# Block 1's attention: values as the stationary operand, heads in pairs on two halves of the array

### What does this kernel compute?

```python
N_HEADS, HEAD_DIM, N_KV, Q_BLOCK, SEQ = 16, 64, 4, 128, 512
...
p_c = masked_softmax(s_c, c_end[None, :] <= tpos[:, None])
o_c = jnp.einsum('bgrqn,bgnd->bgrqd', p_c.astype(dt), v_c)
...
p_s = masked_softmax(s_s, m_s[:, :, None])
o_s = jnp.einsum('bgrqk,bgqkd->bgrqd', p_s.astype(dt), vs_g)
...
p_w = masked_softmax(s_w, m_w)
o_w = jnp.einsum('bgrqk,bgkd->bgrqd', p_w.astype(dt), vw)
return gb[..., 0:1] * o_c + gb[..., 1:2] * o_s + gb[..., 2:3] * o_w
```

### Which lines change?

Rounds now go through two heads of a pair in turn (head_and_tile). Softmax and gate factors are multiplied into the probabilities before they are transposed: two ScalarE copies with a per-row scale for each round, and one VectorE product for each head's compressed rows. The compressed probabilities of a head's four tiles are packed in one 128x128 block, transposed once instead of four times. Products with values have 64 columns of values stationary and 128 query columns moving; the two heads of a pair write the two halves of the partitions of one PSUM bank, by column tiles of the array (tile_position). All three branches accumulate there, already feature-major, so that VectorE's combination and the turning of the heads on TensorE fall away. VectorE copies the second branch's transposed blocks from PSUM, ScalarE the first's. In TensorE's round the scores and the values (of the pair that is complete, every other round) stand ahead of the transposes.

```diff
+        def head_and_tile(n):
+
+            return n // 8 * 2 + n % 2, n % 8 // 2
...
-        PC = region(TT * P).rearrange("p (q n) -> p q n", q=TT)
-        PCT = region(2 * S).rearrange("p (b n) -> p b n", b=2)
-        VC_T = region(NKV * DH)
-        O_TOK = region(2 * S).rearrange("p (b q n) -> p b q n", b=2, q=TT)
+        PC_ROWS = region(2 * TT * NC2).rearrange("p (h n) -> p h n", h=2)
+        PC = PC_ROWS.rearrange("p h (q n) -> p h q n", q=TT)
+        PCT = region(2 * P).rearrange("p (b n) -> p b n", b=2)
+        VC_T = region(TT * NKV * DH).rearrange("p (q f) -> p q f", q=TT)
+        ROWS_3 = region(2 * S).rearrange("p (j n) -> p j n", j=2)
+
+        def probabilities(n, j):
+
+            return tmp[:, 2 * (n % 3) + j] if n % 3 < 2 else ROWS_3[:, j]
...
                 def exps(n):
-                    b, kw = n % 2, (n % 4 + 1) * P
+                    b, kw = n % 2, (head_and_tile(n)[1] + 1) * P
                     a.wait_ge(neg_ready, n + 1)
-                    if n >= 2:
-                        a.wait_ge(tr_done, n - 1)
-                    if n >= 4:
-                        a.wait_ge(combined, n - 3)
+                    if n >= 3:
+                        a.wait_ge(tr_done, n - 2)
                     for j in range(2):
-                        a.activation(by_tile(tmp[:, 2 * b + j, 0:kw]), score_branches(n)[:, j], ACT.Exp, bias=MX[:, b, j:j + 1],
+                        a.activation(by_tile(probabilities(n, j)[:, 0:kw]), score_branches(n)[:, j], ACT.Exp, bias=MX[:, b, j:j + 1],
                                      accum_out=SUMS[:, n % 4, j:j + 1]).then_inc(exp_done, 1)
 
+                def scale_rows(n):
+                    kw = (head_and_tile(n)[1] + 1) * P
+                    a.wait_ge(factor_ready, n + 1)
+                    a.wait_ge(exp_done, 2 * n + 2)
+                    for j in range(2):
+                        rows = probabilities(n, j)[:, 0:kw]
+                        a.activation(rows, rows, ACT.Copy, scale=FACTOR[:, n % 2, j:j + 1]).then_inc(p_scaled, 1)
+
                 def keep_pt(n):
-                    h, qt = n // 4, n % 4
+                    h, qt = head_and_tile(n)
                     a.wait_ge(tr_done, n + 1)
                     if n >= 2:
-                        a.wait_ge(pv_done, n - 1)
+                        a.wait_ge(pv_done, n // 2)
                     kw = (qt + 1) * P
-                    for j in range(2):
-                        a.copy(PT[:, n % 2, j, 0:kw], bank[6 * j][:, 0:kw]).then_inc(pt_act, 1)
+                    a.copy(PT[:, n % 2, 0, 0:kw], bank[0][:, 0:kw]).then_inc(pt_kept, 1)
                     if qt == 0:
-                        a.copy(PCT[:, h % 2, 0:3 * P], bank[0][:, P:4 * P])
-                        a.copy(PCT[:, h % 2, 3 * P:4 * P], bank[6][:, P:2 * P]).then_inc(c_kept, 1)
+                        a.copy(PCT[:, h % 2], bank[0][:, P:2 * P]).then_inc(c_kept, 1)
 
                 def compressed_exp(h):
                     a.wait_ge(c_shifted, h + 1)
-                    a.activation(PC[:, :, 0:NCMP], PC[:, :, 0:NCMP], ACT.Exp).then_inc(c_exp, 1)
+                    a.activation(PC[:, h % 2, :, 0:NCMP], PC[:, h % 2, :, 0:NCMP], ACT.Exp).then_inc(c_exp, 1)
 
                 compressed_exp(0)
+                compressed_exp(1)
                 exps(0)
-                for n in range(NH * TT + 1):
-                    if n >= 1:
-                        keep_pt(n - 1)
+                N = NH * TT
+                for n in range(N + 2):
+                    if n >= 2:
+                        keep_pt(n - 2)
+                    if n < N:
+                        scale_rows(n)
                     if n % 8 == 7 and n // 8 < 6:
                         keep_gate(n // 8 + 2, bank[1])
-                    if n % 4 == 2 and n // 4 + 1 < NH:
-                        compressed_exp(n // 4 + 1)
-                    if n + 1 < NH * TT:
+                    if n % 8 in (2, 4) and n // 8 + 1 < NH // 2:
+                        compressed_exp(n // 8 * 2 + 2 + (n % 8 == 4))
+                    if n + 1 < N:
                         exps(n + 1)
                     if 3 <= n < 7:
                         keys_high(2 + (n - 3) // 2, (n - 3) % 2)
...
-                def combine(n):
-
-                    h, qt = n // 4, n % 4
-                    o = bank[7][:, (n % 2) * 256:(n % 2) * 256 + 3 * DH].rearrange("p (x d) -> p x d", x=3)
-                    to = O_TOK[:, h // 2 % 2, qt, (h % 2) * DH:(h % 2) * DH + DH]
+                def row_factor(n):
+
+                    h, qt = head_and_tile(n)
                     v.wait_ge(exp_done, 2 * n + 2)
-                    link(v.reciprocal(FACTOR, SUMS[:, n % 4, :]))
-                    link(v.tensor_tensor(FACTOR, FACTOR, V_TOK[:, 4, qt, NH + h:h + 2 * NH + 1:NH], ALU.mult))
-                    v.wait_ge(pv_done, n + 1)
-                    link(v.tensor_scalar(to, o[:, 0], FACTOR[:, 0:1], None, ALU.mult))
-                    link(v.scalar_tensor_tensor(to, o[:, 1], FACTOR[:, 1:2], to, ALU.mult, ALU.add))
-                    v.scalar_tensor_tensor(to, o[:, 2], CMP_FACTOR[:, h % 2, qt:qt + 1], to, ALU.mult, ALU.add).then_inc(combined, 1)
+                    link(v.reciprocal(FACTOR[:, n % 2], SUMS[:, n % 4, :]))
+                    v.tensor_tensor(FACTOR[:, n % 2], FACTOR[:, n % 2], V_TOK[:, 4, qt, NH + h:h + 2 * NH + 1:NH],
+                                    ALU.mult).then_inc(factor_ready, 1)
+
+                def keep_second_pt(n):
+
+                    kw = (head_and_tile(n)[1] + 1) * P
+                    v.wait_ge(tr_done, n + 1)
+                    if n >= 2:
+                        v.wait_ge(pv_done, n // 2)
+                    v.tensor_copy(PT[:, n % 2, 1, 0:kw], bank[6][:, 0:kw]).then_inc(pt_kept, 1)
...
                 def compressed_sum(h):
-                    to = CMP_FACTOR[:, h % 2]
+                    to, rows = CMP_FACTOR[:, h % 2], PC[:, h % 2, :, 0:NCMP]
                     v.wait_ge(c_exp, h + 1)
-                    link(v.tensor_reduce(to, PC[:, :, 0:NCMP], AX.X, ALU.add))
+                    link(v.tensor_reduce(to, rows, AX.X, ALU.add))
                     link(v.reciprocal(to, to))
                     link(v.tensor_tensor(to, to, V_TOK[:, 4, :, h:h + 1].rearrange("p q a -> p (q a)"), ALU.mult))
+                    v.tensor_tensor(rows, rows, per_row(to), ALU.mult).then_inc(c_scaled, 1)
 
                 def keep_heads(hp):
-                    v.wait_ge(o_turned, hp + 1)
-                    v.tensor_copy(TURNED[:, hp], bank[3]).then_inc(o_read, 1)
+                    v.wait_ge(pv_done, 4 * hp + 4)
+                    v.tensor_copy(TURNED[:, hp], bank[7]).then_inc(o_read, 1)
...
                 for n in range(N + 3):
-                    if n >= 3:
-                        combine(n - 3)
+                    if n < N:
+                        row_factor(n)
+                    if 2 <= n < N + 2:
+                        keep_second_pt(n - 2)
                     if n + 1 < N:
                         maxima(n + 1)
-                    if n % 4 == 1 and n // 4 + 1 < NH:
-                        compressed_shift(n // 4 + 1)
-                    if n % 4 == 3 and n // 4 + 1 < NH:
-                        compressed_sum(n // 4 + 1)
+                    if n // 8 + 1 < NH // 2:
+                        if n % 8 in (1, 3):
+                            compressed_shift(n // 8 * 2 + 2 + (n % 8 == 3))
+                        if n % 8 in (4, 6):
+                            compressed_sum(n // 8 * 2 + 2 + (n % 8 == 6))
                     if 4 <= n < 8:
                         keys_low(2 + (n - 4) // 2, n % 2)
-                    if n >= 12 and (n - 12) % 8 == 0:
-                        keep_heads((n - 12) // 8)
-                keep_heads(7)
+                    if n >= 10 and (n - 10) % 8 == 0:
+                        keep_heads((n - 10) // 8)
...
                 def transposes(n):
-                    h, qt, b = n // 4, n % 4, n % 2
-                    pe.wait_ge(exp_done, 2 * n + 2)
+                    h, qt = head_and_tile(n)
+                    pe.wait_ge(p_scaled, 2 * n + 2)
                     if n >= 1:
-                        pe.wait_ge(pt_act, 2 * n)
+                        pe.wait_ge(pt_kept, 2 * n)
+                    if n % 8 in (1, 2):
+                        pe.wait_ge(c_kept, n // 8 * 2 + n % 8)
                     if qt == 0:
-                        pe.wait_ge(c_exp, h + 1)
-                        for q in range(TT):
-                            to = bank[0][:, P + q * P:2 * P + q * P] if q < 3 else bank[6][:, P:2 * P]
-                            pe.transpose(to, PC[:, q], ident)
-                    if qt == 1:
-                        pe.wait_ge(c_kept, h + 1)
+                        pe.wait_ge(c_scaled, h + 1)
+                        pe.transpose(bank[0][:, P:2 * P], PC_ROWS[:, h % 2], ident)
                     for j in range(2):
                         for k in range(qt + 1):
```

(116 more changed lines are left out.)

2 lines of the change are left out of this document (added).

### What does the profiler show before the change?

One profiled execution on the slowest core, in us unless ns is written; L12 is line 12 of the kernel. 1 busy time (PEld: TensorE's weight loads), 2 busy tenths in 40 slices (PEclk: granted clock), 3 DMA queues, 4 the chain that ended last, 5 costly groups with the idle time before them and its releaser, 6 DMA issues.

```text
span 2813.2 us, 38287 instructions
## 1 busy us (share of the span) xinstructions
PE 2719.2 (97%) x13208; PEld 2244.6 (80%) x13208; DVE 1590.6 (57%) x2560; ACT 1023.4 (36%) x1775; POOL 1178.3 (42%) x592
## 2 busy tenths in 40 slices
PE   8999999999999999999999999999899999999998
PEld 6877888778888877878887788888677778888886
DVE  8996767574433376466665745536623447643364
ACT  4225655533222254443324411112525553211124
POOL 3442585234444443354423344444342214444443
PEclk9999999999999999999999999999999999999999
DMA  3342000132223233222112332232231112322332
GB/s 140 98 135 83 16 24 9 46 127 99 97 93 98 93 120 100 83 87 72 54 38 85 130 101 97 97 96 92 93 105 61 46 45 95 122 97 97 97 97 90
DMA packets 67460, 242.90 MB, mean 86 GB/s; under 512 B 7771, under 2 KB 10116, under 8 KB 66572
## 3 DMA queue, kind: packets, MB, share of 16 engines
q1 hardware_dynamic: 59760, 215.37, 23.3%
q10 hardware_dynamic: 7580, 25.91, 2.6%
HBM read 232.80 MB, written 6.35 MB: 85 GB/s over the span
## 4 chain that ended last, share of the span: by engine, by line
issue 46%; PE 36%; POOL 14%; DVE 2%; ACT 1%; POOLq 0%; DMA 0%; DVEq 0%; SPq 0%; ACTq 0%
POOL w_lo L431 12%; PE bank L2555 9%; PE bank L2557 9%; PE bank L2556 9%; PE bank L3109 2%; PE bank L3098 2%; PE bank L2880 1%; POOL stat L458 1%; POOL stat L455 1%; PE bank L2770 1%; PE bank L2867 0%; PE bank L2741 0%; DVE big L1904 0%; PE bank L2828 0%; PE bank L2829 0%
## 5 line engine op out<-in xcount | busy, mean ns | idle before, releaser
L431 POOL TENSOR_TENSOR w_lo<-raw,w_hi 128x1024 fp32r<-128x1024 f32 x398 | 972.9, 2445 | 1566.5 <-ACT w_hi L578 1446.0
L2555 PE MATMUL bank<-act,w_hi 128*128 128x512 f32 x3128 | 1258.4, 402 | 54.1 <-POOL w_lo L431 16.4
L2557 PE MATMUL bank<-act,w_lo 128*128 128x512 f32 x3128 | 1226.3, 392 | 0.0
L2556 PE MATMUL bank<-act,w_hi 128*128 128x512 f32 x3128 | 1225.0, 392 | 0.0
L2555 PEld LDWEIGHTS bank<-act,w_hi 128*128 128x128 f32 x3128 | 591.5, 189 | 203.4 <-issue 34.6
L578 ACT CAST w_hi<-raw 128x1024 fp32r<-128x1024 f32 x396 | 415.7, 1050 | 906.7 <-PE bank L2557 884.9
L2557 PEld LDWEIGHTS bank<-act,w_lo 128*128 128x128 f32 x3128 | 591.3, 189 | 126.8
L2556 PEld LDWEIGHTS bank<-act,w_hi 128*128 128x128 f32 x3128 | 592.6, 189 | 120.6 <-issue 5.5
L1664 DVE TENSOR_TENSOR X<-X,bank 128x512 f32 x56 | 38.5, 688 | 241.3 <-PE bank L2557 241.3
L2046 DVE CAST act<-tmp 128x512 f32 x64 | 140.9, 2202 | 10.0 <-DVE tmp L2042 5.2
L1816 DVE SCALAR_TENSOR_TENSOR bank<-big,cols,bank 128x512 f32<-128x512 f32 x174 | 117.1, 751 | 0.4
(11 more groups left out here) (427 smaller groups left out, 2967.3 us busy)
## 6 DMA issues: line engine op xcount, KB each, us to landing
raw<-in_w_dram SPq DMA_DIRECT2D x402, 512.0 KB, 3.5
act_f<-head_rows ACTq DMA_DIRECT2D x8, 768.0 KB, 4.7
proj_rows<-big ACTq DMA_DIRECT2D x4, 1024.0 KB
big<-proj_rows ACTq DMA_DIRECT2D x2, 2048.0 KB, 10.0
X<-in_x_dram SPq DMA_DIRECT2D x4, 512.0 KB, 6.0
act_f<-in_cw1k_dram ACTq DMA_DIRECT2D x4, 512.0 KB, 4.2
cst<-in_consts_dram ACTq DMA_DIRECT2D x2, 648.5 KB, 8.9
X<-big ACTq DMA_DIRECT2D x8, 128.0 KB, 3.2
```

Source lines behind the costliest of these rows:

```text
L431: pool.tensor_tensor(w_lo[:, u], raw[:, u].rearrange("p (k n) -> p k n", k=KT), w_hi[:, u].bitcast(F32), ALU.subtract).then_inc(w_lo_ready, 1)
L2555: pe.matmul(o, l_hi, r_hi, start=start, stop=False)
L2556: pe.matmul(o, l_hi, r_lo, start=False, stop=False)
L2557: return pe.matmul(o, l_lo, r_hi, start=False, stop=stop)
```

### What were the times without the change?

| quantity | value |
|---|---|
| time, median of 3 runs | 2817.4 us |
| the profiled execution: time, span | 2814.94 us, 2813.2 us |
| mean granted TensorE clock | 0.989 |
| PE / PEld busy in the span | 2719.2 us (97%) / 2244.6 us (80%) |
| DVE / ACT / POOL busy | 1590.6 / 1023.4 / 1178.3 us |
| products with values (line 2880), first and last start | 281.2 us, 518.1 us |

### What was predicted before the run?

TensorE set the attention's pace; afterwards a VectorE-ScalarE loop of 3.1 us per round would hold rounds without filler. With 21 us less with filler, 6 us more without and waits uncounted, it took 18 us off: 2799 us, between 2779 and 2822.

### Did it help?

The edit hardly moved the run time (-0.23%).

| quantity | before | after |
|---|---|---|
| time, median | 2815.67 us (20 runs) | 2809.36 us (20 runs) |
| profiled execution's span | 2813.2 us | 2807.3 us |
| mean granted TensorE clock | 0.989 | 0.987 |
| first maxima of the attention (VectorE) | 274.3 us | 278.0 us |
| first unit of conv_merge_gate (TensorE) | 522.02 us | 516.91 us |

The ratio of the times is 0.9977, 95% interval [0.9971, 0.9983]: faster by 6.3 us, where 18 us were forecast (2799 us).

The account below looks back on a forecast made before the run.

Parts of the forecast that it names:

- TensorE's saving: Attention on TensorE: 30 to 35 us less from products with values, 10 us from transposes; some 40 us less needed.
- The switching between whole and tiled array: TensorE's products with values: each switch should cost something, so 30 to 35 us saved instead of 45.
- The sum: Whole attention: 21 us less with filler, 6 us more without it, some waits uncounted; 18 us taken off.
- the waits at the start and between the pair's rounds: Attention's start and rounds of a head pair: waits named in the forecast but left uncounted.
- The rounds with filler: The 48 attention rounds with filler work on TensorE: from about 3.95 to 3.5 us each, 21 us less.
- the loop: VectorE and ScalarE, each round: factor, PSUM copy, maxima, two exponentials, handovers; 3.1 us, up to 4.5 at the widest tile.
- the factor: VectorE's step after the exponentials and before the next maxima: 0.6 us, from 0.405 us and a reciprocal.
- The rounds without filler: The 16 attention rounds without filler: 2.8 us before, held by the VectorE and ScalarE loop at 3.2, 6 us more.
- The strongest other way: Products with values: halves do not overlap, 90 us and more stay, loop adds 6 us and stalls; about 2828 us; slower 0.12.

### Why was the prediction wrong?

**TensorE's saving: right in sum.** The forecast took some 40 us off TensorE: 30 to 35 by two heads side by side on the array, 10 by fewer transposes. TensorE's busy time fell by 37 us: the products with values from 86.1 to 50.3 us, 36 less, and the transposes from 42.2 to 37.9, 4 less. The switching between whole and tiled array was taken at 10 to 15 us of the 45 us that a full overlap would save. It does cost: about 0.1 us on the way in, 0.05 in the first records and 0.1 on the way out, for each of the 32 times that TensorE turns to these products. That makes some 8 us, an estimate from the starts of the records.

**The sum: it does not add up.** 21 us less with filler and 6 us more without it make 15 us, and the waits at the start and between the pair's rounds, left uncounted, were expected to cost something. The forecast still took 18 us off; for the other 3 it gave no term.

**The rounds with filler: the step that failed.** The forecast said: the 48 rounds with filler go from about 3.95 to 3.5 us, 21 us less. They went from 3.95 to 3.86 us, which is 3.4 us in the 40 rounds measured, about 4 in 48. The chain of waits behind them was drawn too short, and this, not TensorE's work, decided the outcome. Two things were missed.

First, the loop was priced at 3.1 us per round through VectorE and ScalarE alone: factor, copy, maxima, exponentials. But the copy in it also releases TensorE's values and transposes, and the scores of the next round stand behind those in TensorE's order. As the copy stood behind a factor that waits for the newest exponentials, TensorE's work was strung on the same chain and no longer ran beside it: 7.72 us for two rounds, measured along the chain. With the copy moved ahead of the factor, and nothing else, the kernel took 2791.98 us, 17 us less, and a filler round 3.48 us. At most some 3 us of that are clock, by an estimate from the mean granted clocks, 0.97 and 0.99.

Second, the factor was priced at 0.6 us with a mean product of 0.405 us, which was itself a warning: the reciprocal of the same 2 elements took 156 ns in the median. The product reads two SBUF tensors and waits until GpSimd's running convolution instruction ends, 1.30 us for 2 elements in one round; after the change it took 0.444 us on average and stood on the chain. Before, with TensorE busy nearly throughout, this mattered little: cutting GpSimd's steps to an eighth of their columns gave 3.4 us there, and 13.8 us after the change. With the product written as two per-row scalings, GpSimd's work untouched, a filler round took 3.55 us and the kernel 2802.35 us.

Both edits together gave 2789.73 us and again 3.48 us a filler round: either remedy opens the same chain. The main cause of the small gain is thus that the change put a product held up by GpSimd, and a copy that TensorE waits for, in series behind the newest exponentials; the order of two statements alone was worth 17 us more.

**The rounds without filler: wrong in sign, and small.** They were forecast at 2.8 us before and 3.2 after, 6 us more. Over 15 of them they took 49.1 us before (3.28 each) and 46.7 after (3.12). The value before was too low. That the value after lies near the forecast is partly luck: without GpSimd the reciprocal and the product take 0.33 us, not 0.6, and the loop is no floor at 3.1 us, as with both edits these rounds took 2.96 us.

**Start and end: left uncounted.** The stage's end became 3.3 us shorter (no turning of heads), its start came 3.7 us later, of which some 2 us lie ahead of anything that the change touches. The first unit of conv_merge_gate, the work behind the attention, started 5.1 us earlier, and the span is 5.9 us shorter: as forecast, that work passed the gain on.

**The strongest other way** (no overlap of the halves) did not come about: the records of the two halves start 6 to 7 ns apart. The order of values and transposes was not the cause either: with the transposes first the kernel took 2814.54 us, 5.2 us more.

### What carries over to other kernels?

When an engine is relieved, draw the chain of waits that it hid as a whole ring, through every engine and over as many rounds as it takes to close, and look at what each in-order queue puts ahead of the statement that another engine waits for; a statement whose inputs are a round old belongs ahead of one that waits for the newest result. An instruction on few elements with a long mean may be a wait in disguise: compare it with a neighbour of the same size, and lay it beside GpSimd's timeline before it goes onto the critical path.

### What did the runs show of the hardware?

- Fp32 products with 64 stationary and 128 moving columns, in alternation on the two halves of the array, pass at 0.061 us a record (36 in 2.19 us), half of the 0.118 us that 64 moving columns against a full array took (16 in 1.89 us). The two halves' records start 6 to 7 ns apart and the next two follow after 109 ns, where on the full array one record followed another after 112 ns. The Trainium skill, "TensorEngine Tiling (Array Packing)", section "Key Properties", says that different tiles can load weights and multiply in parallel; the records agree, in fp32 and with both tiles on the same rows.
- A switch between the whole and the tiled array took about 0.1 us more each way than a step from one group of records to the next took before: 0.21 us from the start of the last score product to the start of the first product with values, and 0.20 us from the start of the last one to the first transpose, where before the change these steps took 0.08 to 0.12 us.
- The granted clock fell behind a wait of TensorE (2.26 us, up to 397.53 us). The windows of 6 us around that wait in the changed kernel:

```profile
390.00:396.00 6.00, 5.28 (x46) 4.45 (x41) 3.73 (x9) 4.75 (x11) 5.44 (x7) 1.00 0.00 0
396.00:402.00 6.00, 4.47 (x38) 4.09 (x39) 1.93 (x7) 3.25 (x11) 5.52 (x6) 0.72 0.01 3
402.00:408.00 6.00, 6.00 (x65) 5.46 (x63) 2.98 (x7) 4.14 (x14) 5.54 (x6) 1.00 0.00 1
```

  In the middle one TensorE was at work 4.47 of 6 us, with its idle time at the start of the window, and the granted clock was 0.72 on average, so part of it ran at 1.2 instead of 2.4 GHz: 28 records of the products with values took 2.66 us there, 0.095 us each. Over rounds 8 to 48 the mean was 0.97, before 0.99. As an estimate from these means, the low clock cost these 40 rounds some 3 us more than before; it was not measured apart.
- Beside GpSimd's convolution the other instructions of VectorE ran at their usual length. With the convolution whole and with it cut, the largest reduction took 1212 and 1218 ns on average, the largest copy from PSUM 690 and 692 ns, the reciprocal 165 and 165 ns; the per-row scalings stayed between 202 and 218 ns. The instructions with two SBUF tensors stretched: the product of the factor (444 against 170 ns), and the compressed branch's products of 4 and of 124 elements per row (294 against 186 ns, 330 against 290 ns).
